# Out-projection by token tile, x split group by group, and the router's small work moved, in a two-layer decoder trunk

## The diff under test

- The last two out-projection units (14 and 15, which sum into the same four banks) ran one after the other, each over both token tiles. Now tile 0 of both runs ahead of tile 1 of both, half by half.
- In `add_and_norm`, tile 0 is normalised ahead of the add of (1, 0) after the mixers, and after the add of (1, 1) after the FFN.
- Transposed x: groups k and k+4 share a bank, instead of 2b and 2b+1. Each group of 256 columns is released by itself to the other engine, instead of two at a time; ScalarE waits for VectorE's step k-4 before it reads group k of a bank's second half.
- `lo` of the next stage's second unit (FFN0+1, MOE0+1) moves ahead of the last adds. For that, `pair` of the expert units is shifted by 2 and `pair_free` follows for the three units behind a mixer.
- The row table of the router is computed in smaller pieces, the second half of it during blocks 2 and 3 of the first expert, which leave the loop; before, all of it was done by unit 10 of that expert.

```diff
--- before.py
+++ after.py
@@ -313,15 +313,16 @@
             for base in (MIX0, MIX1):
                 if 0 <= n - base < MIX_UNITS + OUT_UNITS:
                     return (1, 2, 0, SPLIT)[(n - base) % (SPLIT + 1)]
-            return n % SPLIT
+            return (n + (2 if n >= MOE0 else 0)) % SPLIT
 
         def pair_free(n):
 
             for base in (MIX0, MIX1):
-                if SPLIT <= n - base < MIX_UNITS + OUT_UNITS:
+                if SPLIT <= n - base < MIX_UNITS + OUT_UNITS + SPLIT:
                     return n - SPLIT
             return n - SPLIT + 1
 
+        xT_of = lambda k: ps[:, 4 + k % 4, k // 4 * S:k // 4 * S + S]
         unit3 = lambda t, k: t[:, :].rearrange("p (k n) -> p k n", k=k)
 
         def load_blocks(eng, l):
@@ -557,12 +558,12 @@
             def norm_hi(m, l, which):
 
                 act.wait_ge(pcol_s, 1)
-                for b in range(4):
-                    act.wait_ge(xT_ps, 4 * m + b + 1)
-                    for k in (2 * b, 2 * b + 1):
-                        ins = a.activation(u_hi[:, k, :], ps[:, 4 + b, (k % 2) * S:(k % 2) * S + S], ACT.Copy,
-                                           scale=pc(l, which, k))
-                    ins.then_inc(u_hi_s, 1)
+                for k in range(KD):
+                    if k < 4:
+                        act.wait_ge(xT_ps, 4 * m + k + 1)
+                    else:
+                        act.wait_ge(u_lo_s, KD * m + k - 3)
+                    a.activation(u_hi[:, k, :], xT_of(k), ACT.Copy, scale=pc(l, which, k)).then_inc(u_hi_s, 1)
 
             def mixer(l, base):
                 if l == 0:
@@ -810,12 +811,10 @@
 
             def norm_lo(m, l, which):
 
-                for b in range(4):
-                    dve.wait_ge(u_hi_s, 4 * m + b + 1)
-                    for k in (2 * b, 2 * b + 1):
-                        ins = v.scalar_tensor_tensor(u_lo[:, k, :], ps[:, 4 + b, (k % 2) * S:(k % 2) * S + S],
-                                                     pc(l, which, k), u_hi[:, k, :].bitcast(F32), ALU.mult, ALU.subtract)
-                    ins.then_inc(u_lo_s, 1)
+                for k in range(KD):
+                    dve.wait_ge(u_hi_s, KD * m + k + 1)
+                    v.scalar_tensor_tensor(u_lo[:, k, :], xT_of(k), pc(l, which, k),
+                                           u_hi[:, k, :].bitcast(F32), ALU.mult, ALU.subtract).then_inc(u_lo_s, 1)
 
             def log1p(z, s_, s2, p):
 
@@ -842,13 +841,16 @@
                 dve.wait_ge(acc_part, 2 * m - 1)
                 add(0, 0)
                 add(0, 1)
+                if m % 2:
+                    dve.wait_ge(resid_ready, 4 * m - 2)
+                    norm_tile(m, 0)
                 dve.wait_ge(acc_part, 2 * m)
                 add(1, 0)
-                dve.wait_ge(resid_ready, 4 * m - 1)
-                norm_tile(m, 0)
                 dve.wait_ge(used, last_unit + 1)
                 add(1, 1)
                 dve.wait_ge(resid_ready, 4 * m)
+                if m % 2 == 0:
+                    norm_tile(m, 0)
                 norm_tile(m, 1)
 
             def mixer(l, base):
@@ -1017,6 +1019,7 @@
                         r = resid[:, t, h * BANK:(h + 1) * BANK]
                         ins = v.scalar_tensor_tensor(r, ps[:, 4 + 2 * t + h, :], rstd_rg[:, t:t + 1], r, ALU.mult, ALU.add)
                 own(ins)
+                lo(base + 17)
                 add_and_norm(2 * l + 1, base + 15, 0)
 
 
@@ -1025,7 +1028,6 @@
             dve.wait_ge(pcol_s, 1)
             mixer(0, MIX0)
             norm_lo(1, 0, "ffn")
-            lo(FFN0 + 1)
             dve.sem_inc(hid_s, 1)
 
             def ffn_step(n, par, i, extra, has_down):
@@ -1073,7 +1075,6 @@
             own(ins)
             v.tensor_tensor(chosen, hot1, hot2, ALU.add).then_inc(chosen_s, 1)
             dve.wait_ge(chosen_s, 1)
-            lo(MOE0 + 1)
 
             dve.wait_ge(pos_ps, 1)
             own(v.tensor_tensor(topf, ps[:, SM, 16:16 + TT * E].rearrange("p (t e) -> p t e", t=TT), chosen, ALU.mult))
@@ -1111,14 +1112,18 @@
                 own(v.tensor_tensor(gate_last, hot2[:, :, E - 1], gw2, ALU.mult))
                 own(v.tensor_tensor(gate_last, gate_last, pick[:, 0, 0:TT], ALU.add))
 
+            full = [P, TT, E]
+
             def rows_of_tokens():
 
-                full = [P, TT, E]
                 v.tensor_scalar(beyond, slot_of, float(P) - 0.5, None, ALU.is_gt)
                 own(v.tensor_scalar(base_lo, iota[:, 0:E], float(P), None, ALU.mult))
                 own(v.scalar_tensor_tensor(base_lo[:, E - 1:E], ovc[:, E - 1:E], float(P), base_lo[:, E - 1:E], ALU.mult, ALU.add))
                 own(v.tensor_scalar(base_hi, ovc, float(P), float(P * (E - 3)), ALU.mult, ALU.add))
                 own(v.tensor_tensor(base_hi, base_hi, base_lo, ALU.subtract))
+
+            def rows_of_tokens_2():
+
                 own(v.tensor_tensor(where, beyond, bc(base_hi, 1, full), ALU.mult))
                 own(v.tensor_tensor(where, where, slot_of, ALU.add))
                 own(v.tensor_tensor(where, where, bc(base_lo, 1, full), ALU.add))
@@ -1134,6 +1139,9 @@
                 last_e = where[:, :, E - 1]
                 own(v.scalar_tensor_tensor(last_e, last_e, -float(ZERO_ROW), beyond[:, :, E - 1], ALU.add, ALU.mult))
                 own(v.tensor_scalar(last_e, last_e, float(ZERO_ROW), None, ALU.add))
+
+            def all_rows():
+
                 pick_rows(2)
                 v.tensor_copy(where_u[:, :, :], where_f).then_inc(where_s, 1)
 
@@ -1173,16 +1181,17 @@
                 l_(6)
                 if first == MOE0:
                     gate_weights()
-                    rows_of_tokens()
                 l_(7)
                 hT(0)
                 l_(8)
+                if first == MOE0:
+                    rows_of_tokens()
                 l_(9)
                 mult(first + 7, 1)
                 l_(10)
                 if first == MOE0:
+                    rows_of_tokens_2()
                     pick_rows(0)
-                    rows_of_others()
                 l_(11)
 
                 def block(i, x6):
@@ -1194,7 +1203,14 @@
                     mult(first + 13, i, x6)
                     l_(16, x6)
 
-                with dve.Fori(2, FB - 1) as i:
+                if first == MOE0:
+                    block(2, 0)
+                    rows_of_others()
+                    l_(17)
+                    block(3, 6)
+                    all_rows()
+                    l_(17, 6)
+                with dve.Fori(4 if first == MOE0 else 2, FB - 1) as i:
                     block(i, (i - 2) * 6)
                     l_(17, (i - 2) * 6)
                 if final:
@@ -1270,12 +1286,12 @@
                     if m > 0 and t == 1:
                         keep_warm(7, 6)
                     pe.wait_ge(xn_ready, 2 * m + t + 1)
-                    for k in range(KD):
-                        if m == 2 and t == 0 and k == KD // 2:
+                    for b in range(4):
+                        if m == 2 and t == 0 and b == 2:
                             pe.wait_ge(resid_ready, 4 * m)
-                        c = (k % 2) * S + t * P
-                        ins = T.transpose(ps[:, 4 + k // 2, c:c + P], xn[:, t, k * P:(k + 1) * P], ident[:, :])
-                        if t == TT - 1 and k % 2:
+                        for k in (b, b + 4):
+                            ins = T.transpose(xT_of(k)[:, t * P:(t + 1) * P], xn[:, t, k * P:(k + 1) * P], ident[:, :])
+                        if t == TT - 1:
                             ins.then_inc(xT_ps, 1)
 
             def small_product(which, m):
@@ -1283,8 +1299,7 @@
 
                 keep_warm(3, 6)
                 for k in range(KD):
-                    if k % 2 == 0:
-                        pe.wait_ge(u_lo_s, 4 * m + k // 2 + 1)
+                    pe.wait_ge(u_lo_s, KD * m + k + 1)
                     c = (which * KD + k) * E
                     ins = triple(ps[:, 3, 0:S], lambda a: u_[a][:, k, :],
                                  lambda a: (small_hi, small_lo)[a][:, c:c + P], k == 0, k == KD - 1, False)
@@ -1304,8 +1319,8 @@
                 w = split(n, KD)
                 for c in range(2):
                     for k in range(KD):
-                        if norm is not None and c == 0 and k % 2 == 0:
-                            pe.wait_ge(u_lo_s, 4 * norm + k // 2 + 1)
+                        if norm is not None and c == 0:
+                            pe.wait_ge(u_lo_s, KD * norm + k + 1)
                         ins = triple(ps[:, bank, c * S:(c + 1) * S], lambda a: u_[a][:, k, :],
                                      lambda a: w(a)[:, k, c * P:(c + 1) * P], k == 0, k == KD - 1, False)
                 ins.then_inc(used, 1)
@@ -1417,7 +1432,7 @@
                 unit(11)
                 def out_unit(j, x_of, bank):
                     ready(base + j)
-                    rows_product(base + j, x_of, bank, j % 2 == 0, j % 2 == 1, parts=j == MIX_UNITS + OUT_UNITS - 1)
```

(16 more changed lines are left out.)

## The computation

```python
def reference(x, ...):
    h = x
    for l in range(DEPTH):                                  # DEPTH = 2
        h = h + hybrid_mixer(rmsnorm(h, norm_mix_g[l]), ...)    # ends with y @ w_out
        u = rmsnorm(h, norm_ffn_g[l])
        if l % 2 == 0:
            h = h + swiglu(u, ffn_w_gate[j], ffn_w_up[j], ffn_w_down[j])
        else:
            h = h + moe_swiglu(u, moe_w_router[j], moe_w_gate[j], moe_w_up[j], moe_w_down[j])
    return rmsnorm(h, norm_final_g)

def moe_swiglu(x, w_router, w_gate, w_up, w_down):
    logits = t @ w_router
    top_val, top_idx = lax.top_k(logits, 2)
    gates = ...                                             # softmax over the two
    for e in range(N_EXPERTS):
        out = out + gates[:, e:e + 1] * swiglu(t, w_gate[e], w_up[e], w_down[e])
```

## Where the time went without the edit

| | |
|---|---|
| time, median of 3 runs | 1425.36 us (1423.91 to 1427.14) |
| profiled execution, its own time | 1424.77 us |
| its span | 1423.2 us |
| granted TensorE clock | 0.997 |
| TensorE busy | 1388.5 us (98%) |
| VectorE busy | 1144.5 us (80%) |
| ScalarE busy | 953.7 us (67%) |
| weights and rows moved | 437.48 MB, mean 307 GB/s |

### One profiled run, no edit

The page is one execution under the profiler, slowest core; times in us unless marked ns, Lnnn a source line. Parts: engine busy times, 40 slices in busy tenths (PEclk is TensorE's granted clock), DMA queues, the critical chain, the costliest instruction groups (busy, mean ns, idle before and its releaser), DMA issues.

```text
span 1423.2 us, 20387 instructions
## 1 busy us (share of the span) xinstructions
PE 1388.5 (98%) x7473; PEld 1197.1 (84%) x7473; DVE 1144.5 (80%) x938; ACT 953.7 (67%) x825; POOL 60.0 (4%) x79
## 2 busy tenths in 40 slices
PE   6999999999999999999999999999999999999996
PEld 6997999999997788888888888888888888888885
DVE  5786444447776989988988988898898898889887
ACT  5475434445654777777777777777777777777775
POOL 2011000000000200000000000000000000002000
PEclk9999999999999999999999999999999999999999
DMA  9735555655325899999999999999999999999992
GB/s 280 250 109 189 184 181 192 195 192 160 114 98 197 308 337 397 392 395 392 362 395 377 369 391 387 373 368 395 376 371 394 371 371 386 391 371 389 394 396 107
DMA packets 210232, 437.48 MB, mean 307 GB/s; under 512 B 10792, under 2 KB 58000, under 8 KB 210192
## 3 DMA queue, kind: packets, MB, share of 16 engines
q1 hardware_dynamic: 205776, 423.28, 82.1%
q0 software_dynamic: 4416, 13.65, 2.7%
HBM read 429.03 MB, written 7.87 MB: 307 GB/s over the span
## 4 chain that ended last, share of the span: by engine, by line
PE 92%; DVE 3%; ACT 2%; DMA 2%; issue 1%; SPq 0%; ACTq 0%; DVEq 0%
PE ps L1248 87%; PE ps L1552 2%; DVE w_lo L802 1%; DMA raw<-in_moe_w_up 1%; DMA raw<-in_w_in 1%; ACT w_hi L529 1%; ACT xn L551 1%; PE ps L1508 0%; DVE xn L809 0%; PE ps L1499 0%; PE ps L1373 0%; PE ps L1409 0%; PE ps L1383 0%; PE ps L1388 0%; DVE resid L840 0%
## 5 line engine op out<-in xcount | busy, mean ns | idle before, releaser
L802 DVE TENSOR_TENSOR w_lo<-raw,w_hi 128x2048 fp32r<-128x2048 f32 x398 | 910.2, 2290 | 150.0 <-ACT w_hi L529 148.8
L529 ACT CAST w_hi<-raw 128x2048 fp32r<-128x2048 f32 x398 | 760.9, 1915 | 212.2 <-PE ps L1248 198.5
L1248 PE MATMUL ps<-w_hi,u_hi 128*128 128x512 f32 (+1 forms) x1056 | 404.6, 383 | 3.4 <-DVE w_lo L802 2.6
L1248 PE MATMUL ps<-w_lo,u_hi 128*128 128x512 f32 (+1 forms) x1056 | 398.5, 377 | 0.0
L1248 PE MATMUL ps<-w_hi,u_lo 128*128 128x512 f32 (+1 forms) x1056 | 397.6, 377 | 0.0
L1248 PE MATMUL ps<-w_hi 128*128 128x512 f32 x1072 | 332.0, 391 | 0.0
L1248 PEld LDWEIGHTS ps<-w_hi,u_hi 128*128 128x128 f32 x1056 | 198.7, 188 | 41.6 <-DVE w_lo L802 6.0
L1248 PEld LDWEIGHTS ps<-w_hi 128*128 128x128 f32 x1072 | 199.4, 188 | 40.3
L1248 PEld LDWEIGHTS ps<-w_lo,u_hi 128*128 128x128 f32 x1056 | 198.8, 188 | 37.7
L1248 PEld LDWEIGHTS ps<-w_hi,u_lo 128*128 128x128 f32 x1056 | 199.0, 188 | 35.0
L1248 PE MATMUL ps<-w_lo,w_hi 128*128 128x512 f32 x536 | 208.7, 389 | 0.0
(11 more groups left out here) (275 smaller groups left out, 739.9 us busy)
## 6 DMA issues: line engine op xcount, KB each, us to landing
raw<-in_moe_w_up SPq DMA_DIRECT2D x112, 1024.0 KB, 8.8
raw<-in_moe_w_down SPq DMA_DIRECT2D x111, 1024.0 KB, 7.8
raw<-in_moe_w_gate SPq DMA_DIRECT2D x110, 1024.0 KB, 8.3
raw<-in_w_in SPq DMA_DIRECT2D x24, 1024.0 KB, 8.1
raw<-in_ffn_w_gate SPq DMA_DIRECT2D x11, 1024.0 KB, 5.3
raw<-in_ffn_w_up SPq DMA_DIRECT2D x11, 1024.0 KB, 5.5
raw<-in_ffn_w_down SPq DMA_DIRECT2D x11, 1024.0 KB, 5.0
raw<-in_w_out SPq DMA_DIRECT2D x8, 1024.0 KB, 4.9
```

Of the source, the lines that this page charges most:

```text
L529: a.copy(w_hi[pair(n)][:, :], raw[raw_of(n)][:, :]).then_inc(hi_done, 1)
L802: v.tensor_tensor(w_lo[pair(n)][:, :], raw[raw_of(n)][:, :], w_hi[pair(n)][:, :].bitcast(F32), ALU.subtract).then_inc(lo_done, 1)
L1248: ins = T.matmul(out_ap, lhsT, rhs, start=first and n == 0, stop=final and n == PASSES - 1)
```

## Measured

Run time stayed within half a per cent, down by 0.29%.

The changed kernel takes 1421.5 us (median of 11 runs, 1418.82 to 1422.7) against 1425.55 us of the kernel before (11 runs): ratio 0.9971, 95% interval 0.9963 to 0.9979, so 4.1 us faster (3.0 to 5.3).

What follows compares the result with a forecast made beforehand. TensorE was taken to set the end nearly everywhere (busy 98% of the span), the gains lying where it waits: 2.4 + 0.55 + 1.45 + 1.0 + 1.2 = 6.6 us, giving 1418.7 us, between 1416.0 and 1424.0.

Steps and rivals of the forecast that it cites:

- The out-projection by token tile: At the two norms after a mixer: tile 0 normalised under the products, last add follows at once; 1.2 us each, 2.4 together.
- fits into VectorE's idle time before the last adds: Before the last adds: the split of the next stage's second block, 2.29 us, fits where VectorE is idle.
- The split of x: u_lo operations released singly: 0.75 us at the FFN, 0.35 us at each of two norms behind warming matmuls, 1.45 together.
- The FFN-to-mixer norm: At the norm between FFN and mixer: only ScalarE's second square comes earlier, 0.55 us.
- The split out of the router's path: In the router: the next stage's second split, 2.29 us, leaves the path; positions come back about 1.0 us earlier.
- The row arithmetic out of the first expert's head: At 470 to 490 us, VectorE busy 19.21 of 20 us: the row arithmetic that leaves gives 1.2 us.
- The strongest counter-case, a late gather: Expert 1's row gather, under saturated DMA: if transfers take twice as long, TensorE stalls, 1429 us; slower overall 0.06.

## Review

### Why the prediction was right in direction and range, and too high in size

The forecast was 1418.7 us, 6.6 us saved; measured were 1421.5 us, 4.1 us saved (3.0 to 5.3), and 4.8 us in the profiled execution. The main cause of the gain is the one forecast: waits of TensorE outside the steady products are gone, namely 1.3 us at the norm after mixer 0, 1.3 us up to and at mixer 1's first products, 1.1 us from the norm after mixer 1 to the first expert's first product, and 1.4 us in the first expert's head, the 32 to 34 us behind that product. Against them stand 0.5 us lost at the norm after mixer 1. The size missed mainly by one step. Runs put back the order of the out-projection, the early split and the row arithmetic, each alone; what the split of x and the earlier square gave is read from marks of the traces, and no run tests it.

**The out-projection by token tile, forecast at 1.2 us after each mixer.** After a mixer, tile 0 of the last two units was to run first, so that its normalisation hides under the products of tile 1. After mixer 0 this gave 1.29 us in the trace; with the old order put back alone, 1.16 us were lost there. After mixer 1 the normalisation of tile 1 came 0.51 us later, measured from a mark in mixer 1 (102.24 us instead of 101.73). That 1.7 us is the main part of the 1.8 us by which the trace missed the forecast; the further 0.7 us down to the 4.1 us of all runs lie within the spread between executions (1418.8 to 1422.7 us). The step that failed is that the split of the expert stage's second unit "fits into VectorE's idle time before the last adds". The split of the FFN's second unit does so after mixer 0. After mixer 1 the weights of the first expert unit landed only at 420.6 us, because their load was queued behind a load that waits for mixer 1's output (issued at 412.87). VectorE then made both splits in a row and came to the adds at 429.7 instead of 427.4 us. With that load moved out of the way, and nothing else, the add started at 427.42 and tile 1 was normalised at 435.00 us instead of 436.74: the 1.2 us of the forecast (100.50 us from the mark instead of 101.73). While VectorE is late, the order by tile is itself a loss: from the landing of those weights to the normalisation of tile 1 it took 16.14 us with it, and 15.12 us with the old order put back alone. The warning was in the profile before the change, where SyncE's queue showed the first expert's load behind that of the final norm's row:

```profile
415.46 0.35 SPq L381 DMA_DIRECT2D gain_row<-in_norm_final_g  x1
416.23 0.92 SPq L348 DMA_DIRECT2D raw<-in_moe_w_gate  x2
```

**The split of x, forecast at 0.75 us and twice 0.35 us.** The eight groups of the transposed and normalised tiles were to be released to the next products one by one instead of in pairs. From the normalisation of tile 1 to the FFN's first product the time fell from 3.24 to 2.48 us, by 0.76. Behind the warming matmuls it was 0.39 us in the router (from the normalisation to the copy of the logits, 6.50 to 6.11 us). The Trainium skill, "PSUM — Partial Sum Buffer", section "PSUM bank collisions raise a hardware error", says that ScalarE and VectorE must not touch the same bank and partitions at once; that fits the wait by which ScalarE reads group k of a bank only when VectorE is done with group k-4 of the same bank, and no run here shows a collision.

**The FFN-to-mixer norm, forecast at 0.55 us by ScalarE's earlier square.** ScalarE squared tile 1 earlier, and tile 1 was normalised 0.8 us sooner relative to the FFN (321.78 against 324.65, of which 2.05 were already won). TensorE could not use it. Tile 0's normalisation now comes after the last add, and its transposes and six warming matmuls stand in front. The chain of waits of the changed kernel:

```profile
320.24 0.76 DVE xn L810
321.05 1.09 PE ps L1293 x8
322.14 1.34 PE ps L1281 x12
323.48 0.87 PE ps L1293 x8
```

Lines two and four are the transposes of tile 0 and tile 1, the 12 passes between them the six warming matmuls. Tile 1's transposes started at 323.48, 1.98 us earlier than before, of which 2.05 were already won: nothing at the norm itself. With the shorter wait for the split of x behind it the whole stretch gave 1.30 us of the 1.65 forecast.

**The split out of the router's path, forecast at 1.0 us.** The weight split of the first expert's second unit was to leave VectorE's way to the tokens' positions. With it put back alone, the stretch from the norm to the first expert product took 16.80 instead of 16.10 us: it is worth 0.70 us. The positions were read at 447.09 us, 0.81 us sooner beyond what was already won, but the product that gathers the first expert's rows then stood behind six warming matmuls (12 passes, 1.44 us). Against that the same early split cost 1.74 us ahead of the adds while the load was late. After mixer 1, that one move was a net loss of 1.0 us at the first expert product.

**The row arithmetic out of the first expert's head, forecast at 1.2 us.** What VectorE computes for the table of row numbers was to come later, where VectorE has time. With it put back alone, the head took 33.73 instead of 32.39 us, 1.34 us more, and the kernel 1422.69 us (ratio 0.998). VectorE was the limit there, as its 19.21 busy us of 20 before the change had said.

**The strongest counter-case, a late gather.** The forecast feared that rows gathered late would keep TensorE waiting. The gather was issued at 542.75 us, 26.6 us after the table against 25.8 before, landed 8.1 us later (8.6 before), and the transposes at 561.72 us did not wait. But the late scatter has another price. What the DMA engines moved in the changed kernel from 516 to 546 us, and before the change from 487 to 517 us, in 40 slices of 0.75 us:

```profile
GB/s 415 377 396 412 399 224 287 407 412 375 339 353 361 55 76 85 123 90 27 289 385 410 402 273 87 279 164 38 66 371 426 421 399 394 399 393 388 385 385 388
```

```profile
GB/s 363 71 27 0 0 1 0 0 38 0 57 46 339 404 412 394 407 214 115 134 137 158 128 104 115 71 44 300 404 410 421 416 396 401 390 385 391 382 390 385
```

From 525.75 us the rate stays at 27 to 123 GB/s for 4.5 us, and it falls to between 38 and 279 once more from 534 to 537.75 us. By then GpSimd has issued four scatters of row numbers, at 516.6 to 524.6 us, which take 10 us each to land. The gather of rows comes only at 542.75 us, and with it the rate stays at 385 to 388 GB/s up to 546 us and at 400 from 545 to 560 us: the scatters go with the fall, the gather does not. Before the change the same fall stood at 500 to 507 us, after some 8 us in which the queue had been nearly empty. Now it falls where the stream had just run at 339 to 412. The Trainium skill, "DMA: Bandwidth & Descriptors", section "Specifications", gives 512 B as the least transfer for full rate, with a read-modify-write below that. The scatter writes single 4-byte numbers, and the trace agrees in direction (27 to 123 GB/s); that the read-modify-write is the mechanism no run here tells apart.

**Why removing the one big miss did not make the kernel faster.** With the final norm's load moved, TensorE was through the first expert's head 1.7 us earlier than with the change (483.50 us), yet the kernel took 1421.5 us again: in its trace TensorE waited 3.1 us for weights in 530 to 720 us. With the row arithmetic put back as well no such wait was in the trace, and the kernel took 1420.14 us (ratio 0.9964, 0.9951 to 0.9978, against 0.9973, 0.9964 to 0.9982, with the load alone moved). The executions with the late table waited 0, 0.4, 0.5, 0.9 and 3.1 us in that stretch, those with the early one, the kernel before among them, 0 in all three. This fits the account that the late table and the earlier start draw on the same slack of the weight stream, but does not show it: it is one trace of each kernel but the changed one, and the intervals of the times overlap. Still open is a second such place near 1315 us, behind the gathers of finished expert rows, where one execution waited 1.7 us, one 1.6 us, one 0.3 us, and five not at all; and whether the kernel with both edits is really faster than the change.

### What to carry to other kernels

When a step moves ahead of a critical wait, look up when its data arrive, in the queue of the engine that issues the load: a load that waits for a result holds up every load behind it (here the first expert's was issued at 413.64 us behind such a load, and at 379.33 us ahead of it). Test each boundary on its own; the same order of products gave 1.3 us at one norm and cost 1.0 us at the other, where VectorE was late. And where the weights stream without a gap (here at 368 to 395 GB/s in every 60 us from 540 to 1380 us), look whether microseconds won ahead of it are kept to the end. That small scattered transfers are better put where the stream has a gap is what these traces suggest; the times do not show it.

### What the runs showed of the hardware that was not expected

- With the scatters of 4 x 128 row numbers in them, 520 to 540 us moved 237 to 251 GB/s at a DMA busy share of 0.95 to 1.00 (five executions): the share hardly tells of it, the rate does. Without them the same 20 us moved 394 to 397 GB/s at a share of 1.04 (three executions). The gather of 128 rows that follows went with no such fall: 545 to 560 us moved 396 to 400 GB/s in those five.
- The input projection at the kernel's start took 6.0 to 8.5 us for the same 48 matmuls in different executions, which shifts every later mark by up to 1.5 us. It goes with TensorE's granted clock: over 21.3 to 29.9 us this was 1.00 (2.4 GHz) where they took 6.02 us, 0.80 to 0.81 at 7.37 to 7.50 us, 0.70 at 8.26 and 0.67 at 8.49, where it stood at the 1.2 GHz level (0.50) from 21.3 to 25 us and was back at 1.00 by 30. TensorE had been idle just before, for 3.25 us in the first case, 2.90 us in the changed kernel (7.50 us) and 3.69 us in the last. Distances between marks agree to some hundredths (the head 32.39, 32.39, 32.39, 32.40 and 32.39 us), so a step of 1 us is better read from them than from the time.
